# Two FFNs of a decoder step: gate and up projections by Strassen's seven block products in place of eight

## The chip, the cores and the metric

One core of a Trainium2 chip runs the whole step as one program. The metric is device time in microseconds. The kernel before took 2694.77 us, median of three runs (2694.63 to 2694.93). PE is TensorE, DVE VectorE, ACT ScalarE, POOL GpSimd; SP is SyncE, which here issues DMAs.

## The reference

Two layers over 1024 prompt rows and 32 sample rows, of width 1024: a spatial gating mixer, then stick-breaking attention, each followed by a SwiGLU FFN with a hidden width of 2816. All is float32. The part that changes, for both layers:

```python
def rmsnorm(x, g):
    r = lax.rsqrt(jnp.mean(x * x, axis=-1, keepdims=True) + NORM_EPS)
    return (x * r) * g

def swiglu(x, wg, wu, wd):
    return (jax.nn.silu(x @ wg) * (x @ wu)) @ wd

h = h + swiglu(rmsnorm(h, norm_ffn_g[layer]), w_gate[layer], w_up[layer], w_down[layer])
```

`w_gate` and `w_up` are 1024 x 2816, `w_down` is 2816 x 1024.

## The kernel before

Activations are kept transposed: `h` is 8 tiles of 128 features by R = 1056 rows (KT = 8). PSUM's six banks `ps` are used as two halves of three banks, 352 columns in each; `aux` has the other two. Every float32 product is made of three fp32r products: each operand is split into a high part (rounded to fp32r) and a low part (what is left), and high x high, high x low and low x high are added up in PSUM.

**Order of an FFN.** There are 22 hidden tiles of 128 (FT), in 11 groups of two (FG). `project` (L821) makes one gate or up tile: 8 k-tiles x 3 part products x 3 chunks = 72 matmuls at L830. A group has four of them (gate and up of two hidden tiles, 288 matmuls), and then `down` (L999, 8 output tiles x 2 x 3 x 3 = 144 matmuls) for the group before. The 24 tiles of a step of the loop are written out in this order on PE. The last `down` of layer 1 is `last_sums` (L977).

**PE's inputs.** SP's program loads one weight slab (512 KB, `load`, L477) as soon as its raw buffer is free. POOL's `split` makes the high part (L713) and the low part (L720) of 1024 columns, some slabs ahead. The activations' parts (`in_hi` and `in_lo` in layer 0, `near_hi` and `near_lo` in layer 1) are made once, by ACT and by DVE (`residual`, L1996), with the norm's gain put in. The factor r of each row is not known at the start: `row_sums` (L844) adds the squares on PE, ACT takes the root (L1425), DVE the reciprocal (L1923) into `r_row`, and DVE multiplies each finished tile with it while it takes it from PSUM (`scaled_out`, L1929). ACT then makes silu (L1566), DVE the product (L2074), ACT its high and DVE its low part (L1570, L2065). The hidden tiles never leave SBUF. DVE adds each tile of `down` to `h` (L2087).

**Jobs.** During layer 0's FFN the weights of the attention are split too and put in DRAM: 64 jobs of 512 columns. For each, SP loads `pre_raw` (L530), POOL makes `pre_hi` (L755 or L760), for the 48 with a gain also scales `pre_raw` (L761), and makes `pre_lo` (L764); SP stores both parts (L525), and issues the next load behind that. POOL takes a slab and a job in turn, with two jobs in a row at the end.

**What sets the order.** Nothing is planned at run time. Each engine has its instructions in the order of its program, and waits on counting semaphores. Tile numbers (`T_FFN`, `T_O`), slab numbers (`Q_FFN`) and the table `FREED` turn the order into counts.

Of the kernel before, what the change touches and what calls it, by code (L numbers as in the profile page):

```python
# [18 lines left out]
P = 128  # L19
F32 = mybir.dt.float32  # L20
# [29 lines left out]
Q_FFN = [24, 24 + 6 * FG]  # L50
Q_END = Q_FFN[1] + 6 * FG
# [20 lines left out]
T_KQV = T_FFN[0] + 4 * FG + 8 * FG  # L72
# [26 lines left out]
def freed_by():  # L99


    f = {}
    for n in range(KT):
        f[Q_SGU + n] = T_SGU + n + 1
        f[Q_SGU + KT + n] = T_SGU + tile_of_gate(n)[0] + 1
        f[Q_WOUT + n] = T_WOUT + n + 1
    for q0, t0 in zip(Q_FFN, T_FFN):
        for n in range(4):
            f[q0 + n] = t0 + n + 1
        for g in range(FG - 1):  # L110
            for n in range(4):
                f[q0 + 4 + 6 * g + n] = t0 + 4 + 12 * g + n + 1
            f[q0 + 8 + 6 * g] = f[q0 + 9 + 6 * g] = t0 + 4 + 12 * g + 12
        f[q0 + 6 * FG - 2] = f[q0 + 6 * FG - 1] = t0 + 12 * FG
    return f
# [62 lines left out]

SC = DB * 2 * DL
# [9 lines left out]
def yoco_step(nc, x_prompt, x_sample, cache_k, cache_v, page_table, norm_mix_g, a_w_in, a_v_g, a_ws, a_bs, a_w_out,  # L189
# [4 lines left out]
    with ExitStack() as ctx:  # L194
# [9 lines left out]
        with ExitStack() as in_h:  # L204
            o_back = sb("o_back", [P, 3, R], where=in_h)
# [9 lines left out]
        with ExitStack() as in_raw:  # L215
            sp_part_odd = sb("sp_part_odd", [P, 2, 2, TB], F32R, in_raw)
        w_raw = sb("w_raw", [P, 2, D])
# [46 lines left out]
        with ExitStack() as tail:  # L264
            pre_raw = sb("pre_raw", [P, HALF], where=tail)
            pre_hi = sb("pre_hi", [P, HALF], F32R, tail)
            pre_lo = sb("pre_lo", [P, HALF], F32R, tail)
        with ExitStack() as tail:
# [11 lines left out]
        def ffn_tiles(n, where):  # L280
            return (sb(f"w_hi2_{n}", [P, 2, D], F32R, where), sb(f"w_lo2_{n}", [P, 2, D], F32R, where),
                    sb(f"hid_hi_{n}", [P, 2, 2, R], F32R, where), sb(f"hid_lo_{n}", [P, 2, 2, R], F32R, where),
                    sb(f"gate_{n}", [P, 2, R], where=where), sb(f"up_{n}", [P, 2, R], where=where))

        with ExitStack() as ffn0:
            ffn0_tiles = ffn_tiles(0, ffn0)
# [20 lines left out]
        with ExitStack() as ffn1:  # L307
            near_again = sb("near_again", [P, 2, KT, R], where=ffn1)
            ffn1_tiles = ffn_tiles(1, ffn1)
        FFN_TILES = (ffn0_tiles, ffn1_tiles)  # L310
# [6 lines left out]
        h_dram = nc.dram_tensor("h_kept", (KT, P, R), F32, kind="Internal").ap()  # L317
        o_dram = nc.dram_tensor("o_kept", (PAIRS - 1, P, R), F32, kind="Internal").ap()
# [41 lines left out]
        sgu_out = [sem("sgu_out0"), sem("sgu_out1")]  # L360
        silu_done = sem("silu_done")
        prod_done = sem("prod_done")
        hid_hi_done = sem("hid_hi_done")
        hid_ready = sem("hid_ready")
        bias_done = sem("bias_done")
        h_kept = sem("h_kept_s")
# [63 lines left out]
        def slot(q):  # L430

            for q0, tiles in zip(Q_FFN, FFN_TILES):
                if q0 <= q < q0 + 6 * FG and (q - q0) % 4 >= 2:
                    return tiles[0][:, (q - q0) % 2], tiles[1][:, (q - q0) % 2]

            n = (q + (q >= Q_FFN[1])) % 2
            return w_hi[:, n], w_lo[:, n]

        def slab_slot(r):

            if r < 2:
                return FFN_TILES[0][0][:, r], FFN_TILES[0][1][:, r]
            return w_hi[:, r % 2], w_lo[:, r % 2]
# [20 lines left out]
        def _(sync):  # L464
# [40 lines left out]
            def ffn_load(layer, n, i=0, par=None):  # L505

                q, wg, wu, wd = Q_FFN[layer] + n + 12 * i, w_gate[layer], w_up[layer], w_down[layer]
                if n < 4:
                    load(q, col_slab(wu if n % 2 else wg, n // 2), n % 2)
                    return  # L510
                g, m = divmod(n - 4, 6)
                if m < 4 and n < 6 * FG - 2:
                    load(q, col_slab(wu if m % 2 else wg, 4 * i + 2 * g + 2 + m // 2), n % 2)
                else:
                    load(q, row_slab(wd, 4 * i + (2 * g + m - 4 if n < 6 * FG - 2 else n - 6 * FG + FT)), n % 2)
# [3 lines left out]
            def store_part(j, i=0):  # L519

                at, half = j // 2 + 6 * i, j % 2
                sync.wait_ge(pre_ready, j + 12 * i + 1)
                for kept, part in ((kept_hi, pre_hi), (kept_lo, pre_lo)):
                    dst = kept[ds(at, 1)].rearrange("o p d -> (o p) d")
                    sync.dma_start(dst[:, half * HALF:half * HALF + HALF], as32(part[:])).then_inc(pre_out, 16)  # L525

            def load_part(j, i=0):
                r, half = JOBS[j]
                src = half_slab(b_w_o[0], r - R_O, half) if r >= R_O else half_slab(kqv[r % 3], r // 3 + 2 * i, half)
                sync.dma_start(pre_raw[:].rearrange("p (k m) -> p k m", k=KT // 2), src).then_inc(pre_in, 16)  # L530

            for n in range(16):
                ffn_load(0, n)
                if n == 4:
                    sync.wait_ge(sq_added, 2 * KT)
                    load_part(0)
                if n > 4:
                    store_part(n - 5)
                    load_part(n - 4)
            for i in range(0, (FG - 3) // 2):  # L540
                for c in range(12):
                    ffn_load(0, 16 + c, i)
                    store_part(J_KQV + c - 1, i)
                    load_part(J_KQV + c, i)
            for n in range(2):
                ffn_load(0, 6 * FG - 2 + n)
                for m in range(2):
                    store_part(NJ - 5 + 2 * n + m)
                    load_part(NJ - 4 + 2 * n + m)
            store_part(NJ - 1)  # L550
# [9 lines left out]
            for r in range(2):  # L560
                slab(r, r, r, tile_done, FREED[Q_FFN[0] + 6 * FG - 4 + r])
            for n in range(KT):
                sync.wait_ge(tile_out, T_KQV - KT + n + 1)
                sync.dma_start(h_dram[n], h[:, n, :]).then_inc(h_kept, 16)
# [70 lines left out]
            sync.wait_ge(h_kept, 16 * KT)  # L635
# [13 lines left out]
            for n in range(2):  # L649
                ffn_load(1, n)  # L650
# [1846 lines left out]
```

## Time and profile before

| | |
|---|---|
| median of three runs | 2694.77 us |
| the profiled execution, first to last instruction | 2694.8 us |
| PE busy | 2645.8 us, 98% |
| POOL busy | 986.8 us, 37% |
| DVE busy | 1313.2 us, 49% |
| ACT busy | 754.7 us, 28% |
| share of the ending chain on PE | 91% |
| FFN of layer 0 | about 351 to 1127 us |
| FFN of layer 1 | about 1900 us to the end |

The span of the profiled execution is the time of one program, so sums made from its rows can be set against the median as they are. Busy time counts an instruction's stay in its engine, waits for data ports included. The chain is followed back from the last instruction; where it stays on PE from piece to piece, PE waited for nothing.

### The profile page before, as it was taken

Reading aid. Unit: us, or ns where it says so; the run is one execution under the profiler, and the core shown is the slowest. Engines: PE = TensorE matmul, PEld = TensorE weight load, DVE = VectorE, ACT = ScalarE, POOL = GpSimd, SP = SyncE. Lnnn points to the kernel's source line nnn. Section 1 sums busy time; section 2 is a strip of 40 time slices with the busy share of each in tenths; the row PEclk is TensorE's granted clock in tenths of the full one; section 3 lists DMA queues with packets and bytes.
Section 4 is the critical chain, followed back from the end, with each engine's and each line's share of the span. In section 5 each row is a group of like instructions: output and inputs, shape, how many; then the busy total and the mean of one; then the engine's idle time right before and its main releaser. Section 6 shows DMA issues by size and latency. Waiting matters only on the chain.

```text
span 2694.8 us, 40181 instructions
## 1 busy us (share of the span) xinstructions
PE 2645.8 (98%) x16779; PEld 2541.3 (94%) x16779; DVE 1313.2 (49%) x1407; ACT 754.7 (28%) x1108; POOL 986.8 (37%) x528
## 2 busy tenths in 40 slices
PE   8999999999999999999999999999999999999998
PEld 7989999999999999988888888889999999999997
DVE  4254453333333333668788787894533333333335
ACT  4112110000000000367777777782100000000003
POOL 4643465677777666100000000000534444444330
PEclk9999999999999999999999999999999999999999
DMA  4111133333333333422222322243111111111111
GB/s 128 48 33 33 47 94 98 118 117 118 115 108 111 117 118 110 166 88 80 83 73 75 103 80 83 73 144 122 55 40 47 48 48 48 48 47 40 47 40 73
DMA packets 248199, 219.78 MB, mean 82 GB/s; under 512 B 12890, under 2 KB 211858, under 8 KB 248018
## 3 DMA queue, kind: packets, MB, share of 16 engines
q1 hardware_dynamic: 229858, 207.90, 24.4%
q10 hardware_dynamic: 18160, 9.31, 1.1%
q8 instruction: 132, 2.16, 0.3%
q14 instruction: 49, 0.40, 0.0%
HBM read 162.93 MB, written 54.23 MB: 81 GB/s over the span
## 4 chain that ended last, share of the span: by engine, by line
PE 91%; DVE 5%; ACT 2%; issue 2%; ACTq 0%; DMA 0%; SPq 0%; DVEq 0%
PE ps L830 48%; PE ps L999 18%; PE aux L1138 8%; PE ps L1055 3%; PE ps L1083 3%; PE ps L1403 2%; PE ps L1037 2%; PE ps L1067 2%; PE aux L1149 1%; PE aux L1102 1%; PE aux L1091 1%; DVE sp_part_odd L2133 1%; ACT zb L1612 1%; DVE v_all L1963 1%; PE ps L977 1%
## 5 line engine op out<-in xcount | busy, mean ns | idle before, releaser
L713 POOL TENSOR_TENSOR w_hi<-w_raw,ones_col 128x1024 fp32r<-128x1024 f32 x140 | 272.8, 1949 | 1502.1 <-PE ps L1403 799.3
L720 POOL TENSOR_TENSOR w_lo<-w_raw,w_hi 128x1024 fp32r<-128x1024 f32 x156 | 434.4, 2785 | 12.3
L830 PE MATMUL ps<-near_hi,w_hi 128*128 128x352 f32 x1632 | 355.0, 326 | 3.6 <-DVE near_lo L1906 3.6
L830 PE MATMUL ps<-near_lo,w_hi 128*128 128x352 f32 x1632 | 354.2, 325 | 0.0
L830 PE MATMUL ps<-near_hi,w_lo 128*128 128x352 f32 x1632 | 352.3, 324 | 0.0
L2087 DVE TENSOR_TENSOR h<-h,ps 128x1056 f32<-128x1056 f32 x160 | 200.2, 1251 | 187.4 <-PE ps L999 187.4
L830 PEld LDWEIGHTS ps<-near_hi,w_hi 128*128 128x128 f32 x1632 | 278.7, 189 | 4.4 <-issue 4.1
L830 PEld LDWEIGHTS ps<-near_hi,w_lo 128*128 128x128 f32 x1632 | 280.9, 189 | 0.0
L830 PEld LDWEIGHTS ps<-near_lo,w_hi 128*128 128x128 f32 x1632 | 278.8, 188 | 0.0
L1566 ACT ACTIVATE gate<-gate 128x1056 f32<-128x1056 f32 x44 | 47.9, 1088 | 796.6 <-DVE gate L1929 796.6
L1929 DVE TENSOR_TENSOR up<-ps,r_row 128x1056 f32<-128x1056 f32 x44 | 55.3, 1258 | 442.1 <-PE ps L830 442.1
L830 PE MATMUL ps<-in_hi,w_hi 128*128 128x352 f32 x1104 | 238.9, 324 | 0.4 <-issue 0.4
L830 PE MATMUL ps<-in_lo,w_hi 128*128 128x352 f32 x1104 | 238.1, 324 | 0.0
L830 PE MATMUL ps<-in_hi,w_lo 128*128 128x352 f32 x1104 | 237.5, 323 | 0.0
L999 PE MATMUL ps<-hid_hi,w_hi 128*128 128x352 f32 x1008 | 217.7, 324 | 0.3 <-DVE h L2002 0.3
L999 PE MATMUL ps<-hid_lo,w_hi 128*128 128x352 f32 x1008 | 217.4, 324 | 0.0
L999 PE MATMUL ps<-hid_hi,w_lo 128*128 128x352 f32 x1008 | 216.8, 323 | 0.0
L1929 DVE TENSOR_TENSOR gate<-ps,r_row 128x1056 f32<-128x1056 f32 x44 | 55.3, 1257 | 310.1 <-PE ps L830 310.0
L1570 ACT CAST hid_hi<-up 128x1056 fp32r<-128x1056 f32 x44 | 47.5, 1079 | 531.6 <-DVE up L2074 531.6
L830 PEld LDWEIGHTS ps<-in_hi,w_lo 128*128 128x128 f32 x1104 | 189.0, 188 | 0.0
L830 PEld LDWEIGHTS ps<-in_hi,w_hi 128*128 128x128 f32 x1104 | 187.9, 188 | 1.1 <-issue 0.7
L830 PEld LDWEIGHTS ps<-in_lo,w_hi 128*128 128x128 f32 x1104 | 187.6, 188 | 0.0
(249 smaller groups left out, 4595.9 us busy)
## 6 DMA issues: line engine op xcount, KB each, us to landing
w_raw<-in_w_gate_dram SPq DMA_DIRECT2D x44, 512.0 KB, 3.9
w_raw<-in_w_up_dram SPq DMA_DIRECT2D x44, 512.0 KB, 3.9
w_raw<-in_w_down_dram SPq DMA_DIRECT2D x44, 512.0 KB, 3.5
kept_hi<-pre_hi SPq DMA_DIRECT2D x64, 256.0 KB, 2.0
kept_lo<-pre_lo SPq DMA_DIRECT2D x64, 256.0 KB, 2.6
w_hi<-kept_hi SPq DMA_DIRECT2D x32, 512.0 KB, 3.6
w_lo<-kept_lo SPq DMA_DIRECT2D x32, 512.0 KB, 4.5
w_raw<-in_a_w_in_dram SPq DMA_DIRECT2D x16, 512.0 KB, 3.9
```

Of the source, the lines that this page charges most:

```text
L713: gp.tensor_tensor(hi, raw, one, ALU.mult).then_inc(w_hi_done, 1)
L720: gp.tensor_tensor(lo, raw, as32(hi), ALU.subtract).then_inc(w_ready, 1)
L830: last = mm(out[:, c, 0:CH], w[:, ks], x[:, k, c * CH:c * CH + CH], start=(k == 0 and n == 0), stop=(k == KT - 1 and n == 2))
L999: last = mm(out[:, c, 0:CH], w[:, ns], x[:, buf, f, c * CH:c * CH + CH], start=(f == 0 and m == 0), stop=(f == 1 and m == 2))
L1037: last = mm(ps[:, e, c0:TB], kq[rows, c, kn, P * j:P * j + P], kq[rows, c, qn, TB * b + c0:TB * b + TB], start=(m == 0), stop=(m == 2 and ...
L1055: last = mm(ps[:, 2 + e, c0:TB], neg_tri_r[:], sp_parts[s % 2][:, x, e, c0:TB], start=(first and x == 0), stop=(x == 1), skip_group_check= ...
L1067: last = mm(ps[:, 2 + e, c0:TB], neg_rest_r[:], sp_parts[s % 2][:, x, e, c0:TB], start=False, stop=(x == 1), skip_group_check=True)
L1083: last = mm(ps[:, 4 + e, c0:TB], v_part[:, j, 2 * e:2 * e + 2, :].rearrange("p n d -> p (n d)"), a_part[:, x, e, c0:TB], start=(first and ...
L1138: last = mm(xb[:, 0:CW[chunk]], w[:, ks], x[:, k, cols], start=(k == 0 and m == 0), stop=(k == KT - 1 and m == 2), skip_group_check=True)
L1403: last = mm(out[:, c, 0:CH], w[:, ks], x[:, k, c * CH:c * CH + CH], start=(k == first_k and m == 0), stop=(k == KT - 1 and m == 2))
L1929: vec.tensor_tensor(chunks(dst), ps[:, 3 * par:3 * par + 3, 0:CH], chunks(r_row[:]), ALU.mult)\
L2087: vec.tensor_tensor(chunks(h[:, n, :]), chunks(h[:, n, :]), ps[:, 3 * (n % 2):3 * (n % 2) + 3, 0:CH], ALU.add).then_inc(tile_out, 1)
```

## The change

**The scheme.** Activations A and weights B are cut in halves both ways: A's blocks are 4 k-tiles by H2 = 528 rows, B's are 4 k-tiles of a hidden tile p or of tile p + 11. The block form of Strassen's product with 7 multiplications (the variant of Winograd) makes, for one unit of two gate or two up tiles (NU = 22 units a layer), seven products of 4 k-tiles x 3 part products x 2 chunks of QC = 264 columns = 24 matmuls. Four of B's seven operands are differences (`turn_1` to `turn_4`, DVE, 512 columns), four of A's are sums (S1 to S4, made once a layer, in the opening). The sums mix the two row halves, so they need r before the first S product: A is normed in place (`normed` on POOL, `s1_normed` on DVE). Products with the unnormed A (1, 2, 4) are scaled as they leave PSUM. Eight DVE instructions of 528 columns a unit (`t1` to `c12`) put the products together, six of them with one input in PSUM.

**Parts.** Each of the seven operands of B has its own high part (ACT, `part_high`, 512 columns) and low part (POOL, `part_low`, 512 columns), in a ring of seven slots. Before, POOL made both.

**Down.** It no longer alternates with gate and up. All 22 units come first; their hidden tiles (made over `h`'s second half, `hidden` on 2112 columns) are stored in DRAM, `h` is stored ahead of the FFN and loaded again behind the units; then 11 groups of `down` follow with the same 144 matmuls each. For each group ACT makes high parts (`hid_high`, `wd_high`), DVE `hid_low` and POOL two low parts of `w_down`. Group 0 goes to a buffer `acc`, which group 1 adds to `h`.

**Jobs.** Two a unit from unit 2 on (40), three a group from group 0 on (24), each behind the low parts of the unit or group in POOL's order.

```diff
+UNIT_ORDER = (1, 6, 5, 7, 4, 2, 3)
+OPENING = ((0, 1), (1, 1), (0, 2), (0, 4), (1, 2), (1, 4), (0, 6), (0, 5), (1, 6), (1, 5), (0, 7), (1, 7), (0, 3), (1, 3))
+PRODUCTS = list(OPENING) + [(u, m) for u in range(2, NU) for m in UNIT_ORDER]
+J_NEAR = 40
+def jobs_of_unit(u):
+    return range(2 * (u - 2), 2 * (u - 2) + 2) if u >= 2 else range(0)
+def jobs_of_group(i):
+    return range(min(NJ, J_NEAR + 3 * i), min(NJ, J_NEAR + 3 * i + 3))
...
 @block.sync
+            def unit_load(layer, v):
...
+                if 2 <= v < NU + 2:
+                    sync.wait_ge(part_ready, made(layer, v - 2, 3))
+                elif v >= NU + 2:
+                    sync.wait_ge(wd_ready, 2 * FP * layer + 2 * (v - NU - 2) + 2)
...
+            def next_job(j):
+                if j > 0:
+                    store_part(j - 1)
+                load_part(j)
...
+            def ffn_loads(layer):
+                for u in range(NU):
+                    unit_load(layer, u + 2)
+                    if u >= 2 and u % 2 == 0:
+                        hid_store(layer, u // 2 - 1)
+                    if layer == 0:
+                        for j in jobs_of_unit(u):
+                            next_job(j)
+                for i in range(2):
+                    hid_load(layer, i)
+                hid_store(layer, FP - 1)
+                if layer == 0:
+                    store_part(J_NEAR - 1)
+                    sync.wait_ge(pre_out, 32 * J_NEAR)
+                for n in range(KT):
+                    if n == 0:
+                        sync.wait_ge(hid_out, 32 * FP * (layer + 1))
+                    sync.wait_ge(h_kept[n], 16 * (1 + 2 * layer))
+                    sync.dma_start(h[:, n, :], h_dram[n]).then_inc(h_back[n], 16)
+                for i in range(FP):
+                    if i + 2 < FP:
+                        unit_load(layer, NU + i + 2)
+                        hid_load(layer, i + 2)
+                    if layer == 0:
+                        for j in jobs_of_group(i):
+                            if j > J_NEAR:
+                                store_part(j - 1)
+                            load_part(j)
...
 @block.gpsimd (after the opening, in which `normed` stands between the low parts)
+                for u in range(2, NU + 1):
+                    if u < NU:
+                        for m in UNIT_ORDER:
+                            part_low(layer, u, m)
+                    if layer == 0:
+                        for j in jobs_of_unit(u - 1):
+                            job(j)
...
+                for i in range(FP):
+                    for f in range(2):
+                        pool.wait_ge(wd_hi_done, FP * layer + i + 1)
+                        hi, lo = wd_parts(layer, i, f)
+                        gp.tensor_tensor(lo, raw_of(layer, NU + i)[f], as32(hi), ALU.subtract).then_inc(wd_ready, 1)
+                    if layer == 0:
+                        for j in jobs_of_group(i):
+                            job(j)
...
 @block.tensor
+                def product(u, m, bank, fresh):
+                    pe.wait_ge(part_ready, made(layer, u, m))
+                    hi, lo = ring_slot(layer, u, m)
+                    x_hi, x_lo = moving_of(layer, m)
+                    for k in range(HK):
...
+                        for n, (w, x) in enumerate(((hi, x_hi), (hi, x_lo), (lo, x_hi))):
+                            for c in range(2):
+                                last = mm(pairs[bank][:, c, 0:QC], w[:, ks], x[:, k, c * QC:c * QC + QC], ...)
+                    last.then_inc(mult_done, 1)
+                product(0, 1, 0, True)
+                row_sums(event)
+                product(1, 1, 1, True)
+                copied(0)
+                product(0, 2, 0, False)
+                product(0, 4, 2, True)
+                copied(1)
+                product(1, 2, 1, False)
+                product(1, 4, 3, True)
+                bank_after(0, "c11")
+                product(0, 6, 0, True)
+                bank_after(0, "p4")
+                product(0, 5, 2, True)
+                bank_after(1, "c11")
+                product(1, 6, 1, True)
...
 @block.scalar, opening
+                p1_copy(layer, 0)
+                rms(event)
+                seeds(layer, gain, (last_n,))
...
+                act.wait_ge(r_done, event + 1)
+                p1_copy(layer, 1)
...
+                hid_high(layer, 0)
+                wd_high(layer, 0)
...
 @block.vector, opening from the reciprocal on
+                turn_2_alone(layer, 0)
                 row_scale(event, r_row)
+                seed_added(layer, HK - 1)
+                turn_1(layer, 0)
+                for j in range(HK):
+                    s1_normed(j)
+                    s2_made(j)
+                    if j > 0:
+                        s_low(2, j - 1)
+                s_low(2, HK - 1)
+                c11_scaled(0, a)
+                p4_scaled(0, c)
+                for j in range(HK):
+                    s_low(1, j)
+                turn_2_alone(layer, 1)
+                for j in range(HK):
+                    s3_made(j)
+                c11_scaled(1, b)
+                p4_scaled(1, d)
+                turn_1(layer, 1)
+                t1_scaled(0)
+                t6_added(0, a)
+                for j in range(HK):
+                    s_low(3, j)
+                t1_scaled(1)
+                t6_added(1, b)
+                turn_3(layer, 0)
...
+                for u in range(2, NU):
+                    t1_scaled(u)
+                    t6_added(u, b)
+                    t3_added(u, b)
+                    c22_added(u, c)
+                    if u + 1 < NU:
+                        turn_1(layer, u + 1)
+                        turn_2(layer, u + 1)
+                    p4_scaled(u, d)
+                    if u + 1 < NU:
+                        turn_4(layer, u + 1)
+                        turn_3(layer, u + 1)
+                    else:
+                        hid_low(layer, 0)
+                    c21_taken(u)
+                    c11_scaled(u, a)
+                    c12_added(u, c)
+                    if u % 2:
+                        hidden(u // 2)
```

## Rows read from the trace of the kernel before

**Rows 1.** The page: its span, and PE's line of busy times (part 1).
```profile
span 2694.8 us, 40181 instructions
PE 2645.8 (98%) x16779; PEld 2541.3 (94%) x16779; DVE 1313.2 (49%) x1407; ACT 754.7 (28%) x1108; POOL 986.8 (37%) x528
```

**Rows 2.** The chain of waits in order of time, layer 0: start, length, what.
```profile
365.92 81.42 PE ps L830 x504
...
447.34 23.22 PE ps L999 x144
470.57 46.53 PE ps L830 x288
```

**Rows 3.** Busy time by engine in layer 0's FFN (windows), then granted clock.
```profile
351.00:1130.00 779.00, 777.05 (x4801) 775.22 (x4800) 287.60 (x198) 71.76 (x68) 520.44 (x309) 1.00 0.37 117
```

**Rows 4.** PE's timeline: first and last of 24 matmuls, 288 and 384 columns.
```profile
1200.49 0.30 PE L1138 MATMUL aux<-in_hi,w_hi 128*128 128x288 f32 x1
...
1203.53 0.29 PE L1138 MATMUL aux<-in_hi,w_lo 128*128 128x288 f32 x1
1184.82 0.34 PE L1138 MATMUL aux<-in_hi,w_hi 128*128 128x384 f32 x1
...
1188.81 0.33 PE L1138 MATMUL aux<-in_hi,w_lo 128*128 128x384 f32 x1
```

**Rows 5.** Groups by line and form, DVE: busy us, mean ns of one.
```profile
L2114 DVE TENSOR_TENSOR sp<-zb,sp 128x512 f32<-128x512 f32 x16 | 10.9, 684 | 0.0
...
L1910 DVE SCALAR_TENSOR_TENSOR near_lo<-h,gains,near_hi 128x1056 fp32r<-128x1056 f32 x8 | 16.3, 2051 | 0.0
...
L2087 DVE TENSOR_TENSOR h<-h,ps 128x1056 f32<-128x1056 f32 x160 | 200.2, 1251 | 187.4 <-PE ps L999 187.4
```

**Rows 6.** POOL's lines one by one: shortest, middle, longest in ns.
```profile
L764 POOL TENSOR_TENSOR pre_lo<-pre_raw,pre_hi x64: 1283/1291/1297, 373.2 to 1090.9; 128x512 fp32r<-128x512 f32 x64
...
L761 POOL TENSOR_TENSOR pre_raw<-pre_raw,gains x48: 1032/1038/1048, 510.9 to 1059.7; 128x512 f32<-128x512 f32 x48
...
L720 POOL TENSOR_TENSOR w_lo<-w_raw,w_hi x56: 2389/2423/3328, 402.9 to 1046.6; 128x1024 fp32r<-128x1024 f32 x56
```

**Rows 7.** Timelines of POOL and DVE from 2323 us: start, length, what.
```profile
2323.09 1.90 POOL L713 TENSOR_TENSOR w_hi<-w_raw,ones_col 128x1024 fp32r<-128x1024 f32 x1 [7.25 <-PE ps L830]
2325.07 3.32 POOL L720 TENSOR_TENSOR w_lo<-w_raw,w_hi 128x1024 fp32r<-128x1024 f32 x1
...
2324.27 1.83 DVE L2074 TENSOR_TENSOR up<-gate,up 128x1056 f32<-128x1056 f32 x1
```

**Rows 8.** DVE's timeline in layer 0's opening.
```profile
353.78 6.33 DVE L1910 SCALAR_TENSOR_TENSOR in_lo<-h,gains,in_hi 128x1056 fp32r<-128x1056 f32 x2
360.03 3.47 DVE L1919 TENSOR_TENSOR scratch<-scratch,r_row 128x1056 f32<-128x1056 f32 x1
366.54 6.75 DVE L1923 RECIPROCAL r_row<-scratch 128x1056 f32<-128x1056 f32 x1 [3.04 <-ACT scratch L1425]
```

**Rows 9.** PE's timeline there: the row sums.
```profile
363.56 2.36 PE L844 MATMUL aux<-scratch,neg_ones 128*128 128x352 f32 x6 [1.24 <-DVE scratch L1919]
```

**Rows 10.** An idle stretch in the mixer: PE's timeline, and the windows' row (PEclk: 0.91).
```profile
140.05 1.12 PE L844 MATMUL aux<-scratch,neg_ones 128*128 128x352 f32 x2 [3.15 <-ACT scratch L1425]
...
130.00:150.00 20.00, 16.85 (x90) 15.72 (x89) 9.42 (x4) 5.20 (x6) 7.47 (x4) 0.91 0.18 52
```

**Rows 11.** POOL's and SP's timelines at two jobs in a row.
```profile
1069.47 1.29 POOL L764 TENSOR_TENSOR pre_lo<-pre_raw,pre_hi 128x512 fp32r<-128x512 f32 x1
1074.68 1.04 POOL L755 TENSOR_TENSOR pre_hi<-pre_raw,ones_col 128x512 fp32r<-128x512 f32 x1 [3.92 <-DMA pre_raw<-in_b_w_o_dram]
...
1071.63 0.44 SPq L530 DMA_DIRECT2D pre_raw<-in_b_w_o_dram  x1
```

**Rows 12.** ACT, group by line and form: a cast of 1056 columns.
```profile
L1570 ACT CAST hid_hi<-up 128x1056 fp32r<-128x1056 f32 x44 | 47.5, 1079 | 531.6 <-DVE up L2074 531.6
```

**Rows 13.** Windows at the start, where loads stand in line: last column GB/s.
```profile
10.00:15.00 5.00, 3.92 (x16) 3.14 (x16) 2.08 (x3) 3.00 (x5) 4.92 (x4) 1.00 1.05 399
```

More of the change, by code:

```diff
@@ L204, in yoco_step @@
         with ExitStack() as in_h:
+            pre_raw = sb("pre_raw", [P, R], where=in_h)
+            pre_hi = sb("pre_hi", [P, R], F32R, in_h)
+            pre_lo = sb("pre_lo", [P, R], F32R, in_h)
+        with ExitStack() as in_h:
             o_back = sb("o_back", [P, 3, R], where=in_h)
@@ L430, in slot, with flat, last_slot, raw_of @@
         def slot(q):
[L432 to L437, printed above, removed]
+            return w_hi[:, q % 2], w_lo[:, q % 2]
+        def flat(ap):
+            return ap.rearrange("p k t -> p (k t)")
+        def last_slot(layer):
+            return 1 - layer
+        def raw_of(layer, v):
+            if v % 2 == 0:
+                return w_raw[:, 0], w_raw[:, 1]
+            n = 1 - last_slot(layer)
+            return w_hi_plain[:, n], w_lo_plain[:, n]
@@ L698, in _, with split @@
             gp.tensor_copy(mask_b[:], scratch[:, 0:P]).then_inc(pool_const, 1)
-            def split(q, step, i, par, gain, scaled, ring=2, used=tile_done):
+            def split(q, step, i, par, gain, scaled):
                 at = q + step * i
@@ L1590, in _ @@
+                wd_high(layer, 1)
+                for i in range(2, FP):
+                    hid_high(layer, i)
+                    wd_high(layer, i)
+                if layer == 0:
+                    act.wait_ge(pre_out, 32 * NJ)
+                    act.wait_ge(hid_ready, FP)
+                    residual(T_FFN[0] + KT * (FP - 1), 16, lambda n: (mix_sq, r_row)[n % 2][:], T_FFN[0] + KT * (FP - 1))
+                else:
+                    y_parts()
+            ffn(0, 2, G_FFN0)
             rms(3)
@@ L2080, in ffn @@
[L2080 to L2090 removed]
+                r1, r2 = r_row[:, 0:H2], r_row[:, H2:R]
@@ new lines, in ffn @@
+                turn_3(layer, 1)
+                for j in range(HK):
+                    s4_made(j)
+                t3_added(0, a)
+                c22_added(0, c)
+                for j in range(HK):
+                    s_low(4, j)
+                t3_added(1, b)
+                c22_added(1, d)
+                c21_taken(0)
+                c12_added(0, c)
+                turn_1(layer, 2)
+                turn_2(layer, 2)
+                turn_4(layer, 2)
+                turn_3(layer, 2)
```

855 lines of the change are left out of this document (646 added, 209 removed).

## The prediction

> **What bounds the kernel now.** I read the page's busy shares first: TensorE (PE) works 2645.8 of 2694.8 us, every other engine under half [rows 1]. The chain of waits says which matmuls: in an FFN it alternates between 288 matmuls of gate and up in 46.53 us and 144 of down in 23.22 us, nothing between [rows 2]. Spacing is 161.6 and 161.3 ns, so gate and up (3168 matmuls, 11 such pieces) cost 511.8 us a layer, down 255.4. The windows agree: 777 of 779 us busy in layer 0 at full clock, GpSimd (POOL) 520 and VectorE (DVE) 288 us [rows 3]. So an FFN is as long as its matmuls, and POOL, DVE and the queues cost nothing as long as they keep pace. The question is what the shorter stream leaves them. The profiled execution spans 2694.8 us, the runs' median is 2694.77: the sum is made against 2694.8.
>
> **1. The products.** A unit (22 a layer) is 7 products of 24 matmuls of 264 columns: 3696 matmuls for 3168 of 352. No matmul of 264 columns is in the trace. Those of 288 start 3.04 us apart over 23 steps, 132.2 ns, those of 384 3.99 us, 173.5 [rows 4]. A line through both gives 121.8 ns at 264; 288 in proportion 121.2; the excess over 2.4 GHz that 352 columns show (14.9 ns) 124.9. I take 121.5, nearest the 288 row: 449.1 us, 62.7 less a layer, **125.4 us in all** (ends 102 and 128). A product is 2.92 us, a unit 20.4. The Trainium skill (TensorE: Matmul & The Clock Gate, Back-to-back issue gap) gives columns/2.4 plus 2.5 ns: 149 ns at 352 and 112.5 at 264, a gain of 57 a layer in place of 63. The trace has 161.3 at 352, so the rows decide.
>
> **2. The opening, twice.** DVE feeds everything here. Unloaded it takes 684 ns for 512 columns, 2051 for the scaled low part, 1251 for an eviction [rows 5]; POOL 1.29 us for a low part of 512 columns, 1.04 for a scaling, 2.4 for 1024 columns [rows 6]. The two also exclude each other: a product of two SBUF tiles on DVE, issued at 2324.27 while POOL ran until 2324.99, took 1.83 us in place of 1.25, and the POOL instruction issued next 3.32 in place of 2.39 [rows 7]. So 1056 columns cost POOL 0.93 us and more, a 512-column DVE instruction with two SBUF inputs some 0.55, 2112 columns some 2.2, and one of POOL's costs DVE up to 1.3. The old opening shows it: two 2.05 us instructions took 6.33, a sum of squares 3.47 in place of about 1.25 [rows 8]. The rule behind it (SBUF — State Buffer, Who interferes with whom, in the Trainium skill) calls it an exclusive hold for the whole instruction; the trace agrees. On that page's word a 2112-column DVE instruction, which this trace lacks, would hold POOL for all of its 2.2 us.
>
> Times from E, the end of the last tile before the FFN (350.5 in layer 0). Product (0,1) runs at once, to 2.9. The row sums wait for DVE: residual 1.25, squares, low part, three `seed_added`, squares, some 9.8 with a wait or two. PE idles 6.9 us, then the sums take 2.4 [rows 9], (1,1), (0,2), (0,4) until 21. (1,2) waits for `p1_copy(1)`, which stands on ACT behind the reciprocal (6.75 us [rows 8]): DVE has a low part and five turning steps ahead of it, so it ends at 22.7. (1,2) and (1,4) are done at 29. (0,6) waits for `c11_scaled(0)`, and ahead of that stand 14 DVE instructions with two SBUF inputs (9.7 us) while POOL has nine (8 `normed`, one low part) of 1.29. Taking turns they need some 20: c11 at 43.6, **14 us of idle PE**. Then come four products; (1,6) waits 3.5 for c11(1); (0,7) waits 5 for `turn_3(0)` behind two sets of low parts; with (1,7), (0,3), (1,3) it ends near E+76. The 14 products are 40.9 us, so 35.6 are lost. The old opening lost 3.8 (E to 365.92 less one tile of 11.6 [rows 2]). **+32 a layer, 64 in all.** Without any taking of turns it would be 20 a layer (DVE's own 49 steps of 0.7 remain), with turns at every step 45. Around one idle stretch of 3.15 us the granted clock averages 0.91 over 20 us, that is 3.6 us at 1.2 GHz in place of 2.4 and at most 1.8 us lost [rows 10]; two such stretches an opening are inside these bounds.
>
> **3. Layer 0, units 2 to 21.** POOL makes seven low parts a unit (9.03 us) and two jobs for the attention's weights. A job is 3.48 us (1.04+1.04+1.29 and waits), the first twelve 2.4. Two in a row stand apart: the old kernel's last ones leave 3.92 us, since SyncE (SP) issues two stores and a load only after the first job, and the load lands 3.05 us later [rows 11]. 9.03+6.96+3.92 = 19.9, under 20.4. DVE's holds come on top: t1, c21 (0.55 each) and half a `hidden` (1.1); the turns fall mostly into the gap. That makes 22.2 against 20.4, 14 units, less some 4 us of lead in the ring of seven: **+21** (0 if the holds fall into the gap, 41 if none does). Layer 1 has no jobs: 9 to 12 of 20.4, nothing.
>
> **4. Layer 0, down.** Here POOL's and SP's order decides. *Start.* After unit 21 begins, POOL does low parts (to 8.3), job 36, gap, 37 (19.2), gap, 38 (26.6), gap, 39 (34). SP issues `hid_load` only after it has stored job 38, at 28. It lands near 33, ACT makes `hid_high` and `wd_high` (1.08 us per 1056 columns [rows 12], 2.1 each) by 37, POOL the first `wd` low part by 39.5. PE had finished at 20.4: **+19**. *Group 0.* SP must see the last hidden pair stored, then issues 8 loads of h (4.3 MB), two `w_down` slabs, two hidden tiles, and then the load of job 40, 13.5 us in. The DMA engines moved up to 399 GB/s [rows 13]; 6.7 MB need about 18 us from 8. Job 40 starts at 26.5; three jobs and two gaps end at 44.8; the next `wd` low part stands behind them, ready at 47.2, while PE wants it at 23.2: **+24**. *Groups 1 to 7.* POOL: two low parts 4.8, wait for the next job's load 8 (SP issues it behind four others and 2.1 MB), three jobs 10.4, two gaps 7.8 = 31. PE's group is 23.2. Seven such cycles: **+56**; the four short jobs take back 4, DVE's holds (`hid_low`, the eight `acc` additions of group 1) put about as much on. Together **+99**. Least: the load waits only for its issue (5.7), group 0 at 37: 19+14+40 = 73. Most: holds at each instruction, 34 a cycle: 120.
>
> **5. The rest.** Layer 1's handover to down waits for c11 (0.7 us) and group 1's two DVE additions a tile (2.5 in 2.9, plus `hid_low`): +3 (1 to 5). Loads of `w_gate` and `w_up` (1 MB a unit) and ACT (6 of 20 us) hide under the unit. The stores of h ahead of the FFN hide under tiles of 11.6 us. The end and the attention are as before.
>
> Sum: −125.4 + 64 + 21 + 99 + 3 = +62, **2756 us**.
>
> **The rivals.**
> *A, faster: POOL's queue keeps pace in layer 0.* If the job loads of a group land before POOL gets to them, a group is 4.8+10.4 = 15.2 us of POOL, a unit 16: both fit. Left are products −125, openings +64, +19 for the start, +3: −39, 2656 us. It decides below 23.2 us a group. For it: 3.05 us landings, and POOL only 67% busy before. Against it: each job's load is issued after the job before it, as in the 3.92 us row. Chance 0.13 (of it 0.04 that the openings too are at their 20: −63).
> *B, slower than forecast: the holds at every step*: openings 45 each, units 41, down 120: −125+90+41+120+4 = +130, 2825. The 3.47 and 6.33 us rows speak for it; that most steps find POOL idle or waiting speaks against. 0.15.
> *C, the small matmuls don't pay*: 124.9 ns or more, as at 352 columns: +24 on the forecast, 2780. 0.12. It is against the 288 row.
> *D, the change doesn't do what it says*, that is PE still issues as many columns: excluded by 3696×264 being 7/8 of 3168×352.
> My forecast has 0.60.
>
> **How the numbers follow.** All ends on the good side give −128+40+0+73+1 = −14; on the bad side −102+90+41+120+5 = +154, 2849. A's lower part and B's upper part are left out: 2702 to 2818. This kernel's measurement tells 0.2% (5.4 us) from no change. Faster: A, 0.13, and 0.01 of the tails; same 0.02; slower the rest, 0.84.
>
> **What would show it.** Right: spacing near 0.1215 us in L830's successor; the layer 1 FFN shorter than before by about 30 us, layer 0's longer by about 90; PE idle near 14 us in each opening, ended by DVE; in layer 0's down groups 31 us apart, PE idle ended by POOL's `wd` low parts; POOL's idle ended by `pre_raw` DMAs. Wrong: groups of 23.2 us in layer 0 (rival A), or spacing above 125 ns (C). The forecast fails as a whole if POOL isn't what PE waits for in layer 0.

## The result and the profile after

The changed kernel takes **2805.88 us** (median of four runs, 2802.38 to 2807.66), the kernel before 2694.85 beside it (2694.63 to 2695.07): 1.0407 of its time (95% interval 1.0393 to 1.0422), 111 us more. The forecast was 2756 with a range of 2702 to 2818: the sign and the range held, the sum was 50 us short. The profiled execution took 2805.96 us.

The page of the kernel after: span, busy times, and the start of the chain that ended last, by engine ([rows 1] are those of before).
```profile
span 2804.2 us, 44371 instructions
PE 2567.2 (92%) x17835; PEld 2449.3 (87%) x17835; DVE 1692.0 (60%) x1903; ACT 1019.7 (36%) x1516; POOL 991.8 (35%) x640
PE 55%; POOL 11%; DVE 9%; DMA 7%; issue 4%; ACT 2%; SPq 2%; ACTq 0%; POOLq 0%; DVEq 0%
```
PE works 79 us less and yet the span is 109 longer. POOL's total is the same as before (991.8 against 986.8), 35% of the span: no share of busy time shows what went wrong.

The windows (start:end, length, then busy us of PE, PEld, DVE, ACT and POOL, PE's granted clock, DMA share, GB/s) take it apart. First the two FFNs, whole; then layer 0's opening, its units 2 to 21, down group 0, groups 1 to 7.
```profile
350.10:1249.50 899.40, 744.51 (x5287) 734.52 (x5286) 478.40 (x437) 193.01 (x258) 517.07 (x366) 0.92 0.40 131
2025.40:2804.20 778.80, 730.07 (x5358) 721.76 (x5356) 474.87 (x471) 202.88 (x293) 317.65 (x187) 0.97 0.26 86
...
350.50:426.40 75.90, 48.89 (x340) 46.28 (x338) 71.89 (x69) 26.92 (x43) 39.82 (x26) 0.84 0.12 35
426.40:861.90 435.50, 416.56 (x3361) 412.75 (x3360) 241.49 (x248) 111.10 (x170) 337.51 (x241) 1.00 0.45 143
883.50:934.00 50.50, 25.07 (x144) 24.78 (x144) 17.18 (x12) 3.84 (x3) 13.87 (x12) 0.74 0.53 196
934.00:1175.00 241.00, 180.46 (x1008) 178.11 (x1008) 96.01 (x70) 26.91 (x21) 100.19 (x73) 0.85 0.41 133
```
Layer 0's FFN went from 772.4 us (350.5 to 1122.9) to 899.4, **+127**. Layer 1's went from 794.3 to 778.8, **−15.5**. (Both windows of after begin 0.2 us inside their stage.) The attention between them is some 2 us shorter, which is within its scatter: no run here edits it, and it takes 774.9 to 783.1 us in the ten traces of the new order. So the scheme pays where POOL has no other work, and loses where the attention's weights are prepared beside it. [Rows 3] have the same stage before: PE busy in 777 of 779 us.

The chain in order of time, layer 1, where nothing disturbs (start, length, what): the 168 matmuls of a unit.
```profile
2158.78 17.55 PE ps L1319 x144
2179.26 17.55 PE ps L1319 x144
2199.74 17.55 PE ps L1319 x144
```
144 matmuls of 264 columns in 17.55 us are **121.9 ns** each, and a unit comes every 20.48 us.

The waits of the whole kernel after: who waited, on whom, us in total, times, longest.
```profile
PEld ps L1397 <- issue: 88.0, 8, 25.7
PE ps L1397 <- POOL s_lo L1102: 85.9, 8, 25.5
POOL ring L1065 <- DMA ring_plain<-in_w_v_dram: 80.0, 8, 28.0
```
L1397 are the matmuls of down. Eight times PE stands before a group for POOL's low part of `w_down` (86 us), and POOL stands before it for a job's load. That is the chain DMA, POOL, PE that the forecast drew for layer 0.

One cycle of it, group 2 of layer 0: POOL's timeline, then SP's, then PE's first matmuls (start, length, what, and in brackets the idle time before and what ended it).
```profile
968.12 4.70 POOL L1102 TENSOR_TENSOR s_lo<-w_raw,s_hi 128x1024 fp32r<-128x1024 f32 x2
984.21 1.04 POOL L1065 TENSOR_TENSOR ring<-ring_plain,gains 128x512 fp32r<-128x512 f32 x1 [11.38 <-DMA ring_plain<-in_w_v_dram]
...
991.75 1.04 POOL L1065 TENSOR_TENSOR ring<-ring_plain,gains 128x512 fp32r<-128x512 f32 x1 [4.08 <-DMA ring_plain<-in_w_v_dram]
...
999.14 1.04 POOL L1065 TENSOR_TENSOR ring<-ring_plain,gains 128x512 fp32r<-128x512 f32 x1 [3.92 <-DMA ring_plain<-in_w_k_dram]
...
1002.54 2.34 POOL L1102 TENSOR_TENSOR s_lo<-w_hi_plain,s_hi 128x1024 fp32r<-128x1024 f32 x1
```
```profile
972.85 0.81 SPq L736 DMA_DIRECT2D w_raw<-in_w_down_dram  x2
973.76 0.85 SPq L781 DMA_DIRECT2D a_plain<-hid_kept  x2
974.65 0.47 SPq L749 DMA_DIRECT2D kept_hi<-ring  x1
975.17 0.47 SPq L749 DMA_DIRECT2D kept_lo<-ring  x1
975.68 0.45 SPq L758 DMA_DIRECT2D ring_plain<-in_w_v_dram  x1
```
```profile
970.60 1.22 PE L1397 MATMUL ps<-s_hi 128*128 128x352 f32 x3 [10.50 <-POOL s_lo L1102]
1005.02 1.22 PE L1397 MATMUL ps<-s_hi 128*128 128x352 f32 x3 [8.63 <-POOL s_lo L1102]
```
The first job's load is issued 2.9 us after the low parts end at 972.8, behind two `w_down` slabs and two hidden tiles (2.1 MB), and POOL begins at 984.21, 8.5 us after the issue. In [rows 11] a lone load took 3.05. The other six of groups 1 to 7 look alike: POOL waits 10.7 to 12.4 us for the first load, 11.5 on average. The cycle is 4.7 + 11.4 + three jobs and two gaps = 34.4 us, where PE needs 23.3.

### The profile page after: what moved, and what is told of

It is laid out like the page before. It is cut to its first block, busy times and chain, and to the rows that moved or that the text cites. A ratio compares the mean times of both kernels' runs of the same rounds, so it can differ in the third digit from the quotient of the medians.

```text
span 2804.2 us, 44371 instructions
## 1 busy us (share of the span) xinstructions
PE 2567.2 (92%) x17835; PEld 2449.3 (87%) x17835; DVE 1692.0 (60%) x1903; ACT 1019.7 (36%) x1516; POOL 991.8 (35%) x640
## 4 chain that ended last, share of the span: by engine, by line
PE 55%; POOL 11%; DVE 9%; DMA 7%; issue 4%; ACT 2%; SPq 2%; ACTq 0%; POOLq 0%; DVEq 0%
PE ps L1319 16%; PE ps L1397 8%; PE aux L1526 7%; PE ps L1147 4%; POOL ring L1041 3%; PE ps L1443 3%; PE aux L1319 3%; PE ps L1471 2%; PE ps L1791 2%; PE ps L1425 2%; DMA ring_plain<-in_w_v_dram 2%; PE ps L1455 2%; DVE s_lo L2858 1%; POOL s_lo L1102 1%; DMA ring_plain<-in_w_k_dram 1%
## 5 line engine op out<-in xcount | busy, mean ns | idle before, releaser
L1041 POOL TENSOR_TENSOR ring<-w_raw,ring 128x512 fp32r<-128x512 f32 x46 | 73.1, 1589 | 846.7 <-ACT ring L1959 846.7
L1319 PE MATMUL ps<-s_hi,ring 128*128 128x264 f32 x2016 | 339.0, 286 | 18.1 <-issue 11.8
L1397 PE MATMUL ps<-s_hi 128*128 128x352 f32 x1008 | 229.2, 337 | 116.8 <-POOL s_lo L1102 85.9
L1319 PEld LDWEIGHTS ps<-s_hi,ring 128*128 128x128 f32 x2016 | 285.6, 190 | 19.8 <-issue 12.9
L1397 PEld LDWEIGHTS ps<-s_hi 128*128 128x128 f32 x1008 | 178.3, 197 | 123.3 <-issue 88.0
L1397 PE MATMUL ps<-s_lo,s_hi 128*128 128x352 f32 x1008 | 224.2, 332 | 0.0
L1397 PE MATMUL ps<-s_hi,s_lo 128*128 128x352 f32 x1008 | 223.7, 330 | 0.0
L1319 PE MATMUL ps<-s_lo,ring 128*128 128x264 f32 x1008 | 206.0, 286 | 0.0
L1397 PEld LDWEIGHTS ps<-s_hi,s_lo 128*128 128x128 f32 x1008 | 179.4, 194 | 0.0
L1397 PEld LDWEIGHTS ps<-s_lo,s_hi 128*128 128x128 f32 x1008 | 178.1, 195 | 0.0
L1147 PE MATMUL ps<-near_hi,w_hi 128*128 128x352 f32 x576 | 126.5, 328 | 4.6 <-DVE near_lo L2412 4.6
```

The lines of the kernel that those rows point to most:

```text
L1041: gp.tensor_tensor(lo, src, as32(hi), ALU.subtract).then_inc(part_ready, 1)
L1147: last = mm(out[:, c, 0:CH], w[:, ks], x[:, k, c * CH:c * CH + CH], start=(k == 0 and n == 0), stop=(k == KT - 1 and n == 2))
L1319: last = mm(pairs[bank][:, c, 0:QC], w[:, ks], x[:, k, c * QC:c * QC + QC], start=(fresh and k == 0 and n == 0), stop=(k == HK - 1 and n = ...
L1397: last = mm(out[:, c, 0:CH], w[:, ns], x[:, c * CH:c * CH + CH], start=(f == 0 and m == 0), stop=(f == 1 and m == 2))
```

## The experiments

E1 to E4 ran beside each other (before: 2695.71 us), E5 to E8 likewise (2694.43), E9 later (2696.36), and the kernel after in the session of the result (2694.85); between sessions the kernel before differs by up to 2 us, and so far differences across them are good. Stage times are starts of PE's first matmul of the stage in each trace.

**E1, the job repair in units and groups.** A second set of job buffers, semaphores by parity, and each load issued a job ahead; job 40's load thereby goes out ahead of the eight loads of h:
```diff
             def next_job(j):
+                if j > 1:
+                    sync.wait_ge(pre_ready, j - 1)
+                load_part(j)
                 if j > 0:
                     store_part(j - 1)
-                load_part(j)
...
                     store_part(J_NEAR - 1)
-                    sync.wait_ge(pre_out, 32 * J_NEAR)
+                    load_part(J_NEAR)
+                    all_out(sync, J_NEAR)
...
-                            if j > J_NEAR:
-                                store_part(j - 1)
-                            load_part(j)
-                            if j == NJ - 1:
-                                store_part(j)
+                            if j + 1 < NJ:
+                                sync.wait_ge(pre_ready, j)
+                                load_part(j + 1)
+                            store_part(j)
...
+            if DOUBLE_GROUPS and j % 2:
+                return ring_plain_0[:, 1, 1], ring_0[:, 2, 0], ring_0[:, 2, 1]
             return ring_plain_0[:, 0, 0], ring_0[:, 0, 1], ring_0[:, 1, 0]
```


> Against the changed kernel (2805.9 us): the 64 jobs of layer 0 get a second set of buffers, so that a job's load is issued before the job ahead of it is done. If POOL's single-buffered jobs are what PE waits for in layer 0 (my account of the prediction), the 4 us gaps go: units fall from 21.8 to about 20.5 us, the stall before down from 21.6 to under 5, group 0 from 50.6 to about 25, groups 1 to 7 from 34.4 to layer 1's 24.2 (27.6 for group 1). Layer 0's FFN goes from 899 to about 762 us, the time to about 2668 us, below the kernel of before. Rival: the trips of h and of the hidden tiles through DRAM, with SP's queue, are what holds layer 0; then groups stay over 30 us and the time over 2740 us.

Measured 2693.69 us (2687.64 to 2697.17), 0.9992 of before (0.9982 to 1.0001): 112 us off the kernel after, level with before. Units take 20.5 us and groups 2 to 7 23.3 (group 2 23.8): neither gap costs PE time any more. The second buffers and the earlier loads came together; what each is worth alone was not tried. But the start of down still stood 15 us and group 0 took 40.7. This is where the 25 us against the expectation went. SP's, POOL's and PE's timelines there:
```profile
838.58 1.88 SPq L796 DMA_DIRECT2D a_plain<-hid_kept  x4
...
862.58 3.75 SPq L818 DMA_DIRECT2D h<-h_kept  x8
...
868.59 0.44 SPq L771 DMA_DIRECT2D ring_plain<-in_w_v_dram  x1
```
```profile
848.67 5.50 POOL L1120 TENSOR_TENSOR s_lo<-w_raw,s_hi 128x1024 fp32r<-128x1024 f32 x2 [7.65 <-ACT s_hi L2022]
...
884.01 1.04 POOL L1083 TENSOR_TENSOR ring<-ring_plain,gains 128x512 fp32r<-128x512 f32 x1 [16.86 <-DMA ring_plain<-in_w_v_dram]
```
```profile
852.59 1.25 PE L1415 MATMUL ps<-s_hi 128*128 128x352 f32 x3 [14.76 <-DVE h L2746]
893.29 1.22 PE L1415 MATMUL ps<-s_hi 128*128 128x352 f32 x3 [15.84 <-POOL s_lo L1120]
```
The hidden tiles' load is issued at 838.58, behind the store of job 38 (PE ended the units at 837.8); and job 41's load, issued at 868.59 behind the eight h loads, keeps POOL idle for 16.9 us ahead of the low part that group 1 wants. (PE's row names DVE: the eviction of `c11` stands in its queue behind `hid_low(0)`, which needs these tiles.) Two guesses, then, to be tried in E6 and E7.

**E2, the same in the groups alone** (units as in the kernel after).

> Second buffers for the 24 jobs of the down groups alone. By my account group 0 (50.6) and groups 1 to 7 (241 us together) become 25 and 173 us, while units (21.8) and the stall before down (21.6) stay: 2805.9 - 94 = about 2712 us. If the units' share of the loss were the larger, the time would stay over 2760 us.

Measured 2724.02 us (2722.53 to 2726.95), 1.0109 (1.0092 to 1.0126). So the job repair is worth 82 us in the groups and 30 in the units (E1 against E2: 21 by the units' end, 6 in the start stall behind it). Units stay at 20.5 to 24.0 us, groups 2 to 7 at 23.4. The time is 12 over the expectation because group 0 takes 40.5 us, not 25.

**E3, the opening's norming on VectorE.** The 12 `normed` instructions of each opening move from POOL to DVE, which makes DVE's queue longer and takes its neighbour away:
```diff
                 for j in range(HK):
+                    normed("n11", j)
                     s1_normed(j)
                     s2_made(j)
...
+                for j in range(HK):
+                    normed("n21", j)
...
+                for j in range(HK):
+                    normed("n12", j)
```


> The 12 norming products of each opening go from POOL to DVE, which has 8 us of its own work more for it in each opening. If DVE and POOL exclude each other there (a 528-column DVE instruction takes 1.7 to 1.8 us beside POOL and 0.7 alone), DVE gets through its queue sooner: c11 of unit 0 some 6 us earlier, each opening 6 to 8 us shorter, about 2792 us. If the opening is only as long as DVE's queue, it becomes 8 us longer: about 2822 us.

Measured 2799.33 us (2798.73 to 2799.73), 1.0384 (1.0367 to 1.0401): 6.5 us less with 24 instructions more on the engine that was waited for. POOL's and DVE's timelines in layer 0's opening, the kernel after, then DVE's in E3, where POOL stands idle from 373.7:
```profile
380.22 6.92 POOL L1048 TENSOR_TENSOR h<-h,r_row 128x528 f32<-128x528 f32 x4
380.75 1.79 DVE L2744 TENSOR_TENSOR s_plain<-s_plain,r_row 128x528 f32<-128x528 f32 x1
382.57 1.68 DVE L2749 TENSOR_TENSOR s_plain<-s_plain,h 128x528 f32<-128x528 f32 x1
384.18 1.80 DVE L2765 TENSOR_TENSOR s_lo<-s_plain,s_hi 128x528 fp32r<-128x528 f32 x1
```
```profile
377.49 0.70 DVE L2736 TENSOR_TENSOR h<-h,r_row 128x528 f32<-128x528 f32 x1
378.11 0.70 DVE L2731 TENSOR_TENSOR s_plain<-s_plain,r_row 128x528 f32<-128x528 f32 x1
378.84 0.71 DVE L2741 TENSOR_TENSOR s_plain<-s_plain,h 128x528 f32<-128x528 f32 x1
```
The same instruction takes 1.8 us beside POOL and 0.70 alone; POOL's norming takes 1.73 each there. (0,6) starts at 384.2 in place of 390.5; the openings are 71.6 and 72.2 us in place of 76.4 and 76.5, 4.8 and 4.4 less where 6 to 8 were expected. The two traces show where some of the gain is missing from the total. E3's FFNs are 9.1 and 4.4 us shorter, but its attention, which has no edit, takes 783.1 us in place of 775.7: in two stretches there, 13.6 us in sum, the granted clock is 0.50 to 0.51, and in the kernel after it never falls in that stage.

**E4, the hidden tiles' low part later in the group.**
```diff
-                        if n == 1:
+                        if n == 3:
                             hid_low(layer, i + 1)
```


> One number changed: in the down groups DVE makes the next group's low part behind its fourth eviction in place of its second. If its 4.0 us are 2.2 us of work and 1.8 us of waiting for POOL's low part of w_down, it takes 2.2 us there, PE's 1 us stall a group goes, and groups of layer 1 fall from 24.2 to 23.3 us: about 9 us less in all, 2797 us. If the instruction takes 4 us by itself, groups stay at 24.2 us and the time at 2806.

Measured 2800.29 us (2798.40 to 2805.78), 1.0395 (1.0378 to 1.0412): 5.6 us less. The two spreads overlap (2798.40 to 2805.78 against 2802.38 to 2807.66), so the stage has to show it. DVE's and POOL's timelines in layer 1, the kernel after, then E4:
```profile
2571.32 2.43 POOL L1102 TENSOR_TENSOR s_lo<-w_lo_plain,s_hi 128x1024 fp32r<-128x1024 f32 x1
2571.94 4.02 DVE L2858 TENSOR_TENSOR s_lo<-a_plain,s_hi 128x2112 fp32r<-128x2112 f32 x1
```
```profile
2577.33 2.35 DVE L2858 TENSOR_TENSOR s_lo<-a_plain,s_hi 128x2112 fp32r<-128x2112 f32 x1
```
At n == 1 `hid_low` meets POOL's second low part, takes 4.02 us in place of 2.35 and delays an eviction; each group of layer 1 takes 24.2 us. At n == 3 it meets nothing and they take 23.3. Layer 1's down is 9.4 us shorter in E4's trace, about the 9 expected; layer 0's FFN is 0.7 longer.

**E5, all three together.**

> The three repairs together: two sets of job buffers in units and groups (2693.7 alone), the norming products on VectorE (6.6 off the kernel after), the low part of the hidden rows at n == 3 (5.6 off). If they are worth the same beside each other, 2693.7 - 6.6 - 5.6 = 2681.5, and some 2 us less where the doubled groups had the same VectorE stall: 2678 to 2682. If the opening gives its gain back to the handover (the units end at the same time because a load is late), 2686. Start stall of layer 0's down projection stays 15 us, group 0 about 40 us.

Measured 2673.82 us (2671.77 to 2677.49), 0.9924 (0.9911 to 0.9938). The profiled spans of E1 and E5 differ by 15.7 us: layer 1's FFN is 13.9 shorter (4.7 in the opening, 9.4 in down, where group 1 and the others go from 27.6 and 24.2 us to 24.9 and 23.3), layer 0's 3.7, and the stages without an edit take 2.0 back. The medians differ by 19.9, across two sessions in which the kernel before differs by 1.3. The median lies 4 us below the expectation of 2678 to 2682, which had taken E4's repair at the 5.6 of its medians and not at the 9.4 of its trace. Start stall 14.3, group 0 40.8, as expected.

**E6, E5 without jobs in down group 0** (jobs 40 to 63 in groups 1 to 8).
```diff
-    return range(min(NJ, J_NEAR + 3 * i), min(NJ, J_NEAR + 3 * i + 3))
+    n = (0, 3, 3, 3, 3, 3, 3, 3, 3, 0, 0)
+    return range(J_NEAR + sum(n[:i]), J_NEAR + sum(n[:i + 1]))
```


> The run before with one thing changed: down group 0 of layer 0 has no jobs, they stand in groups 1 to 8. Theory 1 (group 0's 40.7 us come from wd_lo(1) standing on GpSimd behind three jobs whose loads land late behind the 4.3 MB of h loads): group 0 falls to about 30 us, group 8 costs nothing, total 10 us under the run before. Theory 2 (group 0 waits for the hidden rows' and h's own trip through DRAM, on SP's queue, whoever else is there): group 0 stays within 3 us of 40, total the same.

Measured 2656.97 us (2655.99 to 2658.55), 0.9861 (0.9846 to 0.9876): 16.9 under E5, more than the 10 expected. Group 0 takes 25.5 us. The h loads go through DRAM as before, so theory 2 falls: it was the low part behind the jobs, in E1's rows 16.86 us of waiting for a load issued behind h and 6.8 of work on jobs 41 and 42.

**E7, E6 with the last four unit jobs in the groups too** (J_NEAR 36, groups n = (0, 3, 4, 3, 3, 3, 3, 3, 3, 3, 0)).

> The run before with one more change: the last four jobs of the units (36 to 39) stand in the groups, so that units 20 and 21 end with GpSimd and the SP queue free. Theory (the start stall of 15 us is SP's store of job 38 ahead of the first load of hidden rows): the stall falls to 1 to 3 us as in layer 1, 12 us under the run before. Rival (the first hidden rows' load waits for the last unit's products, so the trip of load, high part and low part shows anyway): the stall stays at 10 to 15 us. But layer 1 makes the same trip with a stall of 0.9 us.

Measured 2646.72 us (2644.99 to 2648.59), 0.9824 (0.9811 to 0.9838). SP's timeline, and PE's first matmul of down:
```profile
818.65 1.94 SPq L797 DMA_DIRECT2D a_plain<-hid_kept  x4
```
```profile
833.21 0.74 PE L1403 MATMUL ps<-s_hi 128*128 128x352 f32 x3 [0.68 <-DVE h L2734]
```
The hidden tiles are asked for 13.9 us before the units end and the stall is 0.68 us: the rival falls. Group 0 takes 23.7. Of the 15.2 us gained in those two places 5.9 come back: groups 2 and 3 take 27.7 and 25.3 in place of 23.8 and 23.3. POOL's longest wait for a load in these groups is 21.9 us, behind the h loads, and group 2 now has a fourth job.

**E8, E7 with group 2's loads ahead of the h loads.**
```diff
+                unit_load(layer, NU + 2)
+                hid_load(layer, 2)
                 for n in range(KT):
-                    if n == 0:
-                        sync.wait_ge(hid_out, 32 * FP * (layer + 1))
...
-                    if i + 2 < FP:
+                    if 0 < i and i + 2 < FP:
```


> The run before with SP's order changed: the down weights and hidden rows of group 2 are loaded ahead of the eight h loads (4.3 MB, needed by group 1's additions). If what is left of the stalls in groups 0 and 1 is group 2's input landing behind h, groups 1 and 2 lose some 3 to 6 us of waits in both layers (group 1 of layer 1 27.6 to about 24.5). If it is h itself that group 1 waits for, they stay or grow by the 4 us that the two loads take.

Measured 2645.85 us (2644.52 to 2646.94), 0.9821 (0.9808 to 0.9834), E7 within the spread. Group 1 is 27.3 and 25.7 us in the two layers (26.9 and 26.0 in E7): the 3 to 6 us did not come, so group 2's inputs behind h were not the limit. Whether h itself is, E8 can't tell for layer 0. In layer 1, without jobs, the trace names another: the window of group 1 in E8.
```profile
2384.70:2410.40 25.70, 24.01 (x146) 23.14 (x145) 24.48 (x17) 3.86 (x3) 5.81 (x2) 1.00 0.48 183
```
DVE is busy 24.5 of its 25.7 us, with two additions of 1.25 us for each of eight tiles and one `hid_low` of 2.35; two of the additions take 3.45 and 2.12 beside POOL's two low parts, and all of PE's waits there end with DVE.

**E9, E8 with jobs from group 3 on, four a group** (n = (0, 0, 0, 4, 4, 4, 4, 4, 4, 4, 0)).

> The best version so far (2645.9) with the 28 jobs of layer 0's groups in groups 3 to 9, four a group, none in groups 0 to 2. If the 27.3, 27.4 and 25.4 us of groups 1 to 3 are low parts that stand behind jobs whose loads land behind the h loads, groups 2 and 3 fall to 23.3 and group 1 to the 25.7 us that layer 1 shows without jobs: 7.8 us less. If four jobs in a group are too many for GpSimd (4 x 3.9 us of work, two low parts of 2.4 us = 20.4 us in 23.3), its groups rise above 23.3 and the gain is given back: 2640 to 2646.

Measured 2647.13 us (2646.41 to 2652.45), 0.9825 (0.9811 to 0.9839). Both sentences came true at once, and the sum of them is 1 us above the expected 2640 to 2646: groups 1 to 3 fell from 80.1 to 73.1 us in sum, groups 6 to 9 rose from 93.2 to 102.9. POOL's and one row of DVE's timeline in group 7:
```profile
1013.74 1.04 POOL L1084 TENSOR_TENSOR ring<-ring_plain,gains 128x512 fp32r<-128x512 f32 x1 [5.77 <-DMA ring_plain<-in_w_v_dram]
...
1016.25 3.17 DVE L2874 TENSOR_TENSOR s_lo<-a_plain,s_hi 128x2112 fp32r<-128x2112 f32 x1
1017.16 3.16 POOL L1084 TENSOR_TENSOR ring<-ring_plain,gains 128x512 fp32r<-128x512 f32 x1
...
1026.15 4.78 POOL L1108 TENSOR_TENSOR s_lo<-w_raw,s_hi 128x1024 fp32r<-128x1024 f32 x2
```
Two low parts to the next two (999.73 to 1026.15) are 26.4 us, with one load still waited for 5.77 and one instruction of 1.04 held to 3.16 beside DVE's `hid_low`. Three jobs a group fit, four with loads this late don't.

E7, E8 and E9 lie within 1.3 us of each other, 1.8% under the kernel before. The multiplication scheme is sound; 160 us of the kernel after were in the buffers and the places of its neighbours.

## Why the prediction was right in sign and 50 us short

**1. The products: right.** 121.5 ns forecast, 121.9 measured; both FFNs' 44 units give −122.5 in place of −125.4. The line through [rows 4] was good to 0.1 ns. The 112.5 ns that the Trainium skill's rule gives (TensorE: Matmul & The Clock Gate, Back-to-back issue gap), which the page calls that of an isolated matmul, stands 9.4 ns below the row. Rival C falls.

**2. The openings: right in the mechanism and the sum, the sum partly by luck.** E+76 forecast, E+76.4 and 76.5 measured; (0,6) was to wait 14 us and did 14.1. PE's timeline:
```profile
390.53 0.81 PE L1319 MATMUL ps<-s_hi,ring_last 128*128 128x264 f32 x2 [14.10 <-DVE h L2728]
```
E3 supports the cause, taking turns between DVE and POOL. Less the 3.8 of before and the products' 41.0, that is +31.6 and +31.7. But (0,6) starts at E+40.6, not 43.6, and (1,4) ended at 26.5, not 29: two errors of some 3 us cancel in the wait. The lead is lost again to the clock. In the window of this opening (350.50:426.40) PE is busy 48.9 us with some 43 us of work at full clock, the granted clock being 0.84 on average; (0,6) alone takes 5.2 us in place of 2.92. The forecast had put the two stretches of slow clock at 3.6 us at most, inside its bounds, and none in its sum.

**3. Units of layer 0: right.** +21 forecast, 25.9 over 20 x 20.48 (the 435.5 us window), and PE waits for POOL's low parts where it waits, as in this unit:
```profile
618.80 0.48 PE L1319 MATMUL ps<-a_hi,ring 128*128 128x264 f32 x2 [3.42 <-POOL ring L1041]
```
1.3 of it isn't POOL: unit 2 takes 21.8 us in layer 1 too. E1, without the gaps, ends the units 21 us ahead of E2.

**4. Layer 0's down: the mechanism right, the size wrong**, and this is the step that failed. Start: 19 forecast, 21.5. Group 0: +24 forecast, +27.4. Groups 1 to 7: **+56 forecast, +78.7** (241.1 us against 162.4). Groups 8 and 9: +3.4, where I had let short jobs and holds cancel. In all +131 in place of +99, over the 120 that I gave as the most. What failed is the sentence "wait for the next job's load 8": I had charged the load its issue and an unhurried landing, and its row shows 11.4, with 8.5 us from issue to landing behind 2.1 MB in place of the 3.05 of a lone load. 3.4 us over seven cycles are 24. The upper bound moved only the holds and left this wait alone, though [rows 13] gave an estimate of its price: 2.1 MB at 399 GB/s are 5.3 us ahead of it, and 5.3 + 3.05 would have been 8.4 of the 8.5. That the bytes ahead make the wait is argued from this and not shown: no run changed them alone. The fit is closer than it should be, too, since from 972.85 to 984.21 the DMA engines moved 257 GB/s on average, the job's two stores included. What E1 and E2 show is that the cycle falls to 23.3 us once the load goes out a job ahead into a second buffer.

One thing that looks like a cost isn't: PE's granted clock was 0.85 over groups 1 to 7, so their 1008 matmuls kept it busy 180 us in place of 162. POOL sets the length of these cycles, and PE stood another 8.6 us in each on average (the wait row's 85.9 less 25.5, over seven).

**5. The rest: mis-sized.** +3 forecast. Layer 1's down has 0.9 at its start, 0.4 in group 0, 4.4 in group 1 and 1.0 in each of eight groups, +14. E4 shows the 1.0: I had priced `hid_low` beside the additions of group 1 alone, not in the others, where POOL's low part stands beside it.

Sum of the measured steps: −122.5 + 63 + 26 + 1 (unit 2, layer 1) + 131 + 14 − 2 (attention) = +110.5, where the profiled spans differ by 109.4 and the medians by 111.

Rival A had "a group is 15.2 us of POOL, both fit" and asked for loads that land ahead. E1 made them so and 23.3 us groups came. Yet E1 takes 2694 us and not A's 2656, since A had nothing for group 0 (40.7 us, 17.5 over PE's own) and 3 for layer 1's down, which gave 14. In the kernel as changed A was wrong. B was the nearest in the size of down (120 against 131), but its openings (45) and units (41) measured 32 and 26.

**Left open.** PE still loses some 31 us in each opening of E8 beyond its products, with DVE busy 70 of 71 us in E3's first. What holds group 1 at 27.3 us in layer 0 of E8 was not taken apart between POOL's low parts and the additions on DVE; without jobs there, E9 has 25.8.

## What to carry to other kernels

When the bound engine's stream gets shorter, everything beside it must fit into the shorter step, counted as one cycle per engine: work, plus each round trip of a single buffer, and the trip priced by the bytes queued ahead of it (a price that no run here tested alone). Give such side jobs two buffers and issue each load a job ahead before judging the change, and keep them out of handovers (here the last units, the first group), where a critical load stands in the same queue. Two engines that hold each other are one engine: moving work from the idle one to the busy one can be faster.

## What the runs showed of the hardware

- DVE instructions of 528 columns from two SBUF tiles took 1.7 to 1.8 us beside POOL and 0.70 alone (E3); one of 2112 columns 4.02 and 2.35 (E4). A POOL instruction of 1.04 us took 3.16 once (E9), beside a DVE instruction of 2112 columns that ended at 1019.42, 0.9 us ahead of POOL's. The Trainium skill's exclusive hold (SBUF — State Buffer, Who interferes with whom) describes this, and the rows agree: DVE's 0.70 and the 1.04 that a POOL scaling takes are 1.74 in turn, where DVE advances one instruction in 1.7 to 1.8 us and POOL one in 1.73. In E9 POOL's 3.16 are 1.04 and 2.1 of the 2.35 us of DVE's instruction, as the prediction had estimated for 2112 columns.
- PE's clock fell while PE waited 8.6 and 10.5 us for the groups of this cycle, and came back within the group. The windows of group 2 in the kernel after: granted clock 0.75 in the first 10 us, 1.00 in the next 13.4 (1.2 and 2.4 GHz are the two levels).
```profile
970.60:980.60 10.00, 10.00 (x48) 10.00 (x49) 2.91 (x3) 0.00 (x0) 2.22 (x1) 0.75 0.60 201
980.60:994.00 13.40, 13.40 (x85) 13.40 (x84) 7.28 (x6) 0.00 (x0) 5.43 (x6) 1.00 0.38 127
```
